# Scale and shift of the first layer's input, computed one half of the columns at a time

### What does this kernel compute?

```python
def modulate(x, g, shift, scale):
    return rms_norm(x, g) * (1 + scale) + shift

def sandwich_layer(x, ctx, c, c_ctx, mixer, ffn, last, w_mod, b_mod, g_pre_mix, ...):
    m_lat = jnp.split(jax.nn.silu(c)[:, None, :] @ w_mod + b_mod, N_MOD, axis=-1)   # w_mod: 1024 x 6144
    m_ctx = jnp.split(jax.nn.silu(c_ctx) @ w_mod + b_mod, N_MOD, axis=-1)
    y_lat, y_ctx = mixer(modulate(x, g_pre_mix, m_lat[0], m_lat[1]),
                         modulate(ctx, g_pre_mix, m_ctx[0], m_ctx[1]), last)         # h @ w_in: 1024 x 1536
    ...
```

### Which lines change?

`HEAD_COLS` gives the order in which blocks of 512 columns of `w_mod` are loaded: the scale's first half, the shift's first half, then the second halves. Each block takes two slots, of 512 rows each. The first slot of `w_in` (the first 512 rows of chunk 0) is loaded as the fifth slot, between the two halves. Each block has its own PSUM bank, its own copy, transposition and addition; the transposition became a matmul against eight columns of a constant (`C_SUM`). The four normalised token tiles have buffers of their own (`n_x`). TensorE does the first 512 rows of chunk 0 tile by tile, and between these tiles the rows of the second half of scale and shift, their two transpositions, and the token transpositions of the second half. The loads of `w_mod` for these blocks are 512 columns wide where they were 1024 wide. Constants of slot numbering and of counts are left out below.

```diff
+HEAD_COLS = (2, 0, 3, 1)
+HEAD_BANKS = (0, 1, 7, 6)
+HEAD_X_BANKS = ((2, 3, 4, 5), (2, 3, 7, 6))
+WIN_FIRST = 4
+def head_slot(x, half):
+    s = 2 * x + half
+    return s if s < WIN_FIRST else s + 1
+    for j in range(2):
+        out[j * COND // 2::COND, C_SUM + j] = 1.0
...
+                n_mod = sb("n_mod", [P, 2, KD, P], F32, s)
+                n_x = sb("n_x", [P, TILES, D], F32, s)
@@ loads
+            def fill_head(x):
+                for half in range(2):
+                    s = head_slot(x, half)
+                    dst = raw[:, s % RAW, :].rearrange("p (k n) -> p k n", n=N)
+                    src = a["e_w_mod"].rearrange("o (k p) n -> p (o k) n", p=P)[:, 4 * half:4 * half + 4,
+                                                                               HEAD_COLS[x] * N:(HEAD_COLS[x] + 1) * N]
+                    fill(s, [(dst[:, 0:2], src[:, 0:2]), (dst[:, 2:4], src[:, 2:4])])
-            fill_mods(0, 1)
-            fill_all(WIN0_S, a["e_w_in"], 3)
+            fill_head(0)
+            fill_head(1)
+            fill_projection(WIN_FIRST, a["e_w_in"], 0, 0)
+            fill_head(2)
+            fill_head(3)
+            for x in range(1, 6):
+                fill_projection(win_slot(x), a["e_w_in"], x // 2, x % 2)
@@ ScalarE
-            mod_copy(0, 0)
+            def head_copy(x):
+                act.wait_ge(*used(head_slot(x, 1)))
+                if x:
+                    act.wait_ge(mods["turned"], x)
+                act.activation(mod_row[:], ps[:, HEAD_BANKS[x], :], ACT.Copy).then_inc(mods["row"], 1)
+            def head_hi(half, i):
+                act.wait_ge(norms[0]["t1"], 4 * half + i + 1)
+                act.activation(hh[:, 4 * half:4 * half + 4, i * P:(i + 1) * P], n_mod[:, i % 2, 4 * half:4 * half + 4, :],
+                               ACT.Copy).then_inc(norms[0]["hi"], 1)
+            head_copy(0)
+            head_copy(1)
+            split_to(WIN_FIRST)
+            for i in range(3):
+                head_hi(0, i)
+            head_copy(2)
+            head_hi(0, 3)
+            head_copy(3)
             split_to(WIN0_S + 1)
-            norm_hi(norms[0], (0,), f_mod)
+            head_hi(1, 0)
+            head_hi(1, 1)
             split_to(WIN0_S + 2)
-            norm_hi(norms[0], (1, 2, 3), f_mod, 1)
+            head_hi(1, 2)
+            head_hi(1, 3)
@@ VectorE
+            def head_modulate(half, i):
+                e, j = 4 * half + i, i // LAT_TILES
+                dve.wait_ge(norms[0]["xt"], e + 1)
+                if i >= 2:
+                    dve.wait_ge(norms[0]["hi"], e - 1)
+                    dve.wait_ge(norms[0]["lo"], e - 1)
+                for kk in range(4):
+                    k = 4 * half + kk
+                    ins = dve.tensor_scalar(n_mod[:, i % 2, k, :], ps[:, HEAD_X_BANKS[half][i], kk * P:(kk + 1) * P],
+                                            coef_a[:, 0, 0, k, j:j + 1], mod[:, 0, k, j:j + 1], ALU.mult, ALU.add)
+                ins.then_inc(norms[0]["t1"], 1)
...
+            head_take(0)
+            head_coefficients(0)
+            head_take(1)
+            dve.wait_ge(mods["taken"], 2)
+            chain.wait()
+            head_modulate(0, 0)
+            split_to(WIN_FIRST)
+            head_lo(0, 0)
+            for i in range(1, TILES):
+                head_modulate(0, i)
+                head_lo(0, i)
+            head_take(2)
+            head_coefficients(1)
+            head_take(3)
+            dve.wait_ge(mods["taken"], 4)
             dve.wait_ge(st["coef0"], 1)
-            for i in range(TILES):
-                modulate(i)
-                if i == 0:
-                    split_to(WIN0_S)
-                split(i)
-                split_to(WIN0_S + 1 + (i > 0))
+            head_modulate(1, 0)
+            split_to(WIN0_S + 1)
+            head_lo(1, 0)
+            for i in range(1, TILES):
+                head_modulate(1, i)
+                head_lo(1, i)
+                if i == 2:
+                    split_to(WIN0_S + 2)
@@ TensorE
+            def head_rows(x, half):
+                s = head_slot(x, half)
+                pe.wait_ge(raw_landed[s % RAW], 32 * (s // RAW + 1))
+                for c in range(4):
+                    ins = pe.matmul(ps[COND * c:COND * (c + 1), HEAD_BANKS[x], :], cond[:, 4 * half + c, :],
+                                    raw[:, s % RAW, c * N:(c + 1) * N], start=(half == 0), stop=(half == 1))
+                ins.then_inc(slot_used, 1)
+            def head_turn(x):
+                pe.wait_ge(mods["row"], x + 1)
+                for b in range(4):
+                    ins = pe.matmul(ps[:, HEAD_BANKS[x], 8 * b:8 * b + 8], mod_row[:, b * P:(b + 1) * P],
+                                    const[:, C_SUM:C_ALL], start=True, stop=True)
+                ins.then_inc(mods["turned"], 1)
...
+            head_rows(0, 0)
+            head_rows(0, 1)
             pe.wait_ge(misc_loaded, 16 * 9)
...
+            for i in range(TILES):
+                pe.wait_ge(norms[0]["xn"], i + 1)
+                head_x(0, i)
+            head_rows(1, 0)
+            head_turn(0)
+            head_rows(1, 1)
+            head_turn(1)
+            head_rows(2, 0)
+            use(WIN_FIRST)
+            pe.wait_ge(norms[0]["lo"], 1)
+            head_tile(0, 0)
+            head_rows(2, 1)
             pe.wait_ge(st["vec"], 2)
-            mod_turn(0, 0)
-            norm(norms[0], 1, norm0_banks, f_tmp, 3)
+            head_rows(3, 0)
+            head_turn(2)
+            pe.wait_ge(norms[0]["lo"], 2)
+            head_tile(0, 1, (0, 1))
+            head_rows(3, 1)
+            head_tile(0, 1, (2, 3))
+            head_x(1, 0)
+            head_x(1, 1)
+            head_turn(3)
+            pe.wait_ge(norms[0]["lo"], 3)
+            head_tile(0, 2)
+            pe.wait_ge(mods["taken"], 3)
+            head_x(1, 2)
+            pe.wait_ge(mods["taken"], 4)
+            head_x(1, 3)
+            pe.wait_ge(norms[0]["lo"], 4)
+            head_tile(0, 3).then_inc(slot_used, 1)
+            use(win_slot(1))
+            for t in range(TILES):
+                pe.wait_ge(norms[0]["lo"], TILES + t + 1)
+                ins = head_tile(1, t)
+            ins.then_inc(slot_used, 1)
```

More of the change, by code:

```diff
@@ L82 @@
 C_E8 = C_TRI + P
-C_ALL = C_E8 + EXPERTS
+C_SUM = C_E8 + EXPERTS
+C_ALL = C_SUM + 8
 def shape_constants():
@@ L107, in shape_constants, with win_slot, done_no @@
     out[:, C_TRI:C_E8] = i[:, None] < i[None, :]
-    out[:, C_E8:C_ALL] = np.arange(EXPERTS)[None, :]
-    return out
+    out[:, C_E8:C_SUM] = np.arange(EXPERTS)[None, :]
+    for j in range(2):
+        out[j * COND // 2::COND, C_SUM + j] = 1.0
+    return out
+HEAD_COLS = (2, 0, 3, 1)
+HEAD_BANKS = (0, 1, 7, 6)
+HEAD_MORE = len(HEAD_COLS) - 1
+HEAD_X_BANKS = ((2, 3, 4, 5), (2, 3, 7, 6))
[3 more added lines that the diff above has]
+    return s if s < WIN_FIRST else s + 1
+def win_slot(x):
+    return WIN0_S + x if x else WIN_FIRST
 def mod_slot(g, k=0):
-    return KD * g + k if g == 0 else KD * g + 6 + k
+    return KD * g + 6 + k
 def is_mod(s):
-    return s < WIN0_S or WIN0_S + 6 <= s < WOUT0_S
+    return s != WIN_FIRST and s <= WIN0_S or WIN0_S + 6 <= s < WOUT0_S
+def done_no(s):
+    if s == WIN_FIRST:
+        return WIN0_S + 1
+    return s if WIN_FIRST < s <= WIN0_S else s + 1
 def split_no(s):
@@ L126, in split_slot @@
 def split_slot(n):
-    return n + WIN0_S if n < 6 else n + KD * MODS
+    return win_slot(n) if n < 6 else n + KD * MODS
 MOD_PARTS = [(0, range(KD)), (1, range(KD))] + [(g, range(4 * h, 4 * h + 4)) for g in range(2, MODS) for h in range(2)]
@@ L209, in build @@
                 vrow1 = sb("vrow1", [80, P], F32, s)
+            with ExitStack() as s:
+                n_mod = sb("n_mod", [P, 2, KD, P], F32, s)
+                n_x = sb("n_x", [P, TILES, D], F32, s)
             with ExitStack() as s:
@@ L313, in used @@
         def used(s, turns=0):
-            return slot_used, turns * RAW + s + 1
+            return slot_used, turns * RAW + done_no(s)
         even_plan = {"groups": 2 * TILES, "even": True}
@@ L441, in fill @@
                 if before >= 0 and is_mod(before):
-                    sp.wait_ge(slot_used, before + 1)
+                    sp.wait_ge(slot_used, done_no(before))
                 elif before >= 0:
@@ L673, in mod_copy @@
                 act.wait_ge(*used(mod_slot(g, ks[-1])))
-                if part:
-                    act.wait_ge(mods["turned"], part)
+                act.wait_ge(mods["turned"], HEAD_MORE + part)
                 act.activation(mod_row[:], ps[:, bank, :], ACT.Copy).then_inc(mods["row"], 1)
@@ L951, in mod_take @@
                 layer, n = g // (MODS // 2), 16 * (g % (MODS // 2))
-                dve.wait_ge(mods["turned"], part + 1)
+                dve.wait_ge(mods["turned"], HEAD_MORE + part + 1)
                 if ks[0]:
-                    dve.wait_ge(mods["taken"], part)
+                    dve.wait_ge(mods["taken"], HEAD_MORE + part)
```

(104 more changed lines are left out.)

### What did one profiled run look like?

The page is one execution under the profiler, slowest core; times in us unless marked ns, Lnnn a source line. Parts: engine busy times, 40 slices in busy tenths (PEclk is TensorE's granted clock), DMA queues, the critical chain, the costliest instruction groups (busy, mean ns, idle before and its releaser), DMA issues.

```text
span 1917.9 us, 25945 instructions
## 1 busy us (share of the span) xinstructions
PE 1827.0 (95%) x9352; PEld 1461.1 (76%) x9352; DVE 1345.5 (70%) x1138; ACT 1098.7 (57%) x1040; POOL 86.2 (4%) x118
## 2 busy tenths in 40 slices
PE   4999999999999999988899999999999999999997
PEld 1866577888788888756688888888888888888875
DVE  2576548545654462374688888888888888888877
ACT  3234546343533452244477777777777777777765
POOL 2010002100000000030100000000000000000100
PEclk8999999999999999999899999999999999999999
DMA  9456889955365544133599999999999999999993
GB/s 346 149 192 248 314 234 281 324 182 190 132 214 180 193 136 143 55 62 116 197 380 369 384 380 366 389 365 385 381 363 390 366 388 378 365 389 355 386 367 142
DMA packets 261829, 535.83 MB, mean 279 GB/s; under 512 B 34243, under 2 KB 79443, under 8 KB 261763
## 3 DMA queue, kind: packets, MB, share of 16 engines
q1 hardware_dynamic: 253424, 507.01, 73.9%
q0 software_dynamic: 8336, 27.95, 4.3%
HBM read 511.82 MB, written 23.07 MB: 279 GB/s over the span
## 4 chain that ended last, share of the span: by engine, by line
PE 89%; DVE 4%; ACT 2%; issue 2%; DMA 1%; SPq 0%; POOL 0%; DVEq 0%; ACTq 0%
PE ps L1438 26%; PE ps L1440 26%; PE ps L1439 26%; PE ps L1456 2%; PE ps L1643 2%; PE ps L1662 2%; DMA raw<-in_e_w_mod 1%; PE ps L1904 1%; PE ps L1617 1%; DVE wlo L939 1%; DVE neg_max L1073 1%; PE ps L1677 1%; PE ps L1483 0%; PE ps L1624 0%; PE ps L1563 0%
## 5 line engine op out<-in xcount | busy, mean ns | idle before, releaser
L939 DVE TENSOR_TENSOR wlo<-raw,whi 128x2048 fp32r<-128x2048 f32 x428 | 978.3, 2291 | 301.9 <-ACT whi L663 301.2
L663 ACT ACTIVATE whi<-raw 128x2048 fp32r<-128x2048 f32 x428 | 819.3, 1918 | 371.8 <-PE ps L1440 367.6
L1438 PE MATMUL ps<-whi,hh 128*128 128x512 f32 x1504 | 596.3, 396 | 13.6 <-DVE wlo L939 7.0
L1440 PE MATMUL ps<-wlo,hh 128*128 128x512 f32 x1504 | 588.8, 391 | 0.0
L1439 PE MATMUL ps<-whi,hl 128*128 128x512 f32 x1504 | 588.5, 391 | 0.0
L1438 PEld LDWEIGHTS ps<-whi,hh 128*128 128x128 f32 x1504 | 284.2, 189 | 73.1 <-DVE wlo L939 7.7
L1440 PEld LDWEIGHTS ps<-wlo,hh 128*128 128x128 f32 x1504 | 284.3, 189 | 60.4
L1439 PEld LDWEIGHTS ps<-whi,hl 128*128 128x128 f32 x1504 | 284.5, 189 | 56.8
L1438 PE MATMUL ps<-whi,m_hth 128*128 128x512 f32 x448 | 177.5, 396 | 1.9 <-DVE m_htl L1370 1.9
L1439 PE MATMUL ps<-whi,m_htl 128*128 128x512 f32 x448 | 177.5, 396 | 0.0
L1440 PE MATMUL ps<-wlo,m_hth 128*128 128x512 f32 x448 | 177.5, 396 | 0.0
(11 more groups left out here) (245 smaller groups left out, 1497.2 us busy)
## 6 DMA issues: line engine op xcount, KB each, us to landing
raw<-in_o_w_gate SPq DMA_DIRECT2D x224, 512.0 KB, 5.3
raw<-in_o_w_up SPq DMA_DIRECT2D x224, 512.0 KB, 5.7
raw<-in_o_w_down SPq DMA_DIRECT2D x224, 512.0 KB, 5.1
raw<-in_e_w_mod SPq DMA_DIRECT2D x48, 512.0 KB, 10.9
raw<-in_o_w_mod SPq DMA_DIRECT2D x48, 512.0 KB, 6.0
raw<-in_e_w_gate SPq DMA_DIRECT2D x44, 512.0 KB, 3.7
raw<-in_e_w_up SPq DMA_DIRECT2D x44, 512.0 KB, 4.7
raw<-in_e_w_down SPq DMA_DIRECT2D x44, 512.0 KB, 4.3
```

Of the source, the lines that this page charges most:

```text
L663: act.activation(whi[:, n % SPLIT, :], raw[:, s % RAW, :], ACT.Copy).then_inc(hi_ready, 1)
L939: dve.tensor_tensor(wlo[:, n % SPLIT, :], raw[:, s % RAW, :], whi[:, n % SPLIT, :].bitcast(F32), ALU.subtract).then_inc(lo_ready, 1)
L1438: pe.matmul(out, lh, rh, start=start, stop=False)
L1440: return pe.matmul(out, lh, rl, start=False, stop=stop)
```

### How fast was the old version?

| what | before |
|---|---|
| median of three runs | 1918.73 us (1918.71 to 1921.6) |
| the profiled execution's own time | 1919.6 us |
| its span in the trace | 1917.9 us |
| TensorE busy | 1827.0 us (95%) |
| VectorE, ScalarE busy | 1345.5 us (70%), 1098.7 us (57%) |
| chain that ended last | TensorE 89%, VectorE 4%, ScalarE 2%, DMA 1% |
| first matmul of a `w_in` product | at 45.93 us |
| last matmul of the third chunk | ends at 114.79 us |

### What was predicted before the run?

DMA was taken to bound the kernel until the first product, then almost gapless TensorE to 114.79 us. Starting 12.4 us earlier, less 7 us of interleaved work, gave net 5 us or a little less: 1914.0 us, range 1911.0 to 1917.5.

### What happened to the run time?

The edit hardly moved the run time (-0.24%).

The kernel became faster: a median of 1916.51 us against 1921.28 us of the kernel before, 20 runs of each; the ratio is 0.9976 with a 95% interval of 0.9969 to 0.9984, that is 4.6 us (3.1 to 6.0). The profiled execution of the changed kernel took 1912.18 us, one of its two shortest, so its span is not the measure of the gain.

What follows compares the result with a forecast made beforehand.

Steps and rivals of the forecast that it cites:

- the clock: At the first products: the low clock costs about the same as before, where 13 matmuls took 5.7 us at 0.50.
- the end: After the third chunk, at 114.79 us before: what is gained by then should reach the end nearly whole.
- The start: First product waits for five slots instead of nine and starts at about 33.5 us, 12.4 us earlier.
- the rows of the fourth slot: Before the first product: fourth slot lands near 25.6 us, with 0.15 us a slot for halved width; its rows take 1.1.
- handing over: Between the steps ahead of the first product: about 0.6 us.
- The work between the products: Rows 3.2, two transpositions 1.2, sixteen token transpositions 2, perhaps 0.5 of waiting: 7 us between the products.
- VectorE was ready in time: Between the products: VectorE's second half is ready just before TensorE asks.
- The sum: First product 12.4 us earlier, less 7 us of interleaved work, low clock unchanged: net 5 us or a little less.
- The strongest way to a loss: First half chunk: clock stays at 0.50, some 35 more matmuls take 0.44 instead of 0.225 us, costing 7.5 us; 1921 us.

Runs made afterwards that it cites:

- a second set: The changed kernel run again with no edit, against the kernel before: ratio 0.9979 (0.9968 to 0.9989), 4.0 us.

### Why was the prediction right, and where it was not?

The main cause: TensorE multiplies half of the first chunk while the rest of the scale and shift columns of `w_mod` still lands. From the rows of the first slot to the head transpositions behind the third chunk the kernel before takes 97.17 and 97.09 us in two traces, the changed one 90.81 and 90.58: 6.4 us less. With TensorE's order alone changed, so that no product starts before the second half is ready, that stretch is 97.42 us and the time is 1.0011 of before (0.9998 to 1.0024), though the halved modulation and the early weight slot are still there.

The early products act in two ways. They use TensorE while the loads run, and with them its clock is at 1.00 while the second half is prepared; without them it was at 0.50 from 34 to 47 us. When idle matmuls, whose results nobody uses, hold the clock at 1.00 in the order without early products, the stretch is 93.66 us and the time 0.9990 of before (0.9979 to 1.0001). So of the 6.7 us that the loss of the early products costs, 3.8 come by way of the clock and at most 3.0 are the overlap itself. What the halved modulation and the early weight slot are worth when the clock is held is not shown: that run is 3.4 us shorter than the kernel before, but no run holds the clock there without delaying the first product.

- The forecast was 4.7 us less, 1914.0 us for a kernel of 1918.73 (three runs); over 20 runs the kernel before has 1921.28 and the changed one 1916.51, 4.6 us less (ratio 0.9976, 0.9969 to 0.9984), and a second set gives 4.0. That the difference came out so close is in part luck, as two misses about cancel (see the clock and the end).
- The start. It was forecast that the first product would start at 33.5 instead of 45.93 us, behind the fourth slot, half a modulation, a weight split and half a token split. It started at 33.97 and 34.31, and the slots came every 2.70 us, so the sum was right. Two of its terms missed and cancelled: the rows of the fourth slot ran at 26.58 and not at 25.6 us, because TensorE was still at token transpositions, the rows of the third slot and a row transposition until then, and the 0.6 us put down for handing over hardly occurred, as VectorE went from the modulation (29.66) to the weight split (30.94) and the token split (33.14) without a pause.
- The work between the products: three slots of rows, two transpositions of the row and sixteen of tokens were put at 7 us with the waiting. The gaps that they leave between products, by the starts of their neighbours, sum to 6.4 us (2.86 + 1.08 + 1.69 + 0.79). With the clock held at 1.00 by idle matmuls in both kernels, the stretch from the first product to the head transpositions is 7.25 us longer in the changed one. VectorE was ready in time, with about 0.2 us of waiting at 61.5 us.
- The clock. The prediction let the low clock cost the same before and after and counted TensorE as almost gapless from the first product on. This is the step that missed, by 1.8 us, and not because of the clock. In the changed kernel the first 7 products run at 0.50 and cost about 1.5 us (3.12 us, where 7 at 1.00 take 1.59); with idle matmuls ahead of them 1.4 us came back. The kernel before loses 3.2 us behind its first product, however long the clock is low: in one trace 13 products were slow and TensorE waited 0.20 us for VectorE's split of the third token tile, in the other 7 were slow, as in the changed kernel, and it waited 1.37 us. Both went on 14.12 us behind the first product. So VectorE, not TensorE, set the pace there, and the change frees the products of that.
- The sum. The start is 11.8 us earlier (28.4 us behind the first rows became 16.6), the interleaved work costs 7.25, and 1.8 us less are lost behind the first product: 6.4 us, where the prediction had 12.4 less 7 and nothing for the third term.
- The strongest way to a loss was said to be a clock that stays at 0.50 through the interleaved work. It did not happen: from 37.2 to 45.9 us the clock is 1.00 and TensorE busy throughout. It is the order without early products that shows the danger: 0.50 from 34 to 47 us and rows of 1.93 us instead of 1.06.
- The end. It was said that 5 us or a little less would be gained at the end of the third chunk and reach the end nearly whole. The first number was too small, 6.4; the second statement isn't borne out, as the times show 4.0 to 4.6 us. Whether some 2 us are given back each time is open: from the head transpositions to the end of the span the two traces of before take 1803.3 and 1807.8 us, those of the changed kernel 1802.5 and 1805.8, and all eight traces lie between 1801.8 and 1807.8, in no order by kernel. Part of that spread is a wait of 1.1 us for the rest of `w_mod` that only one of the two traces of the changed kernel has. Another part is the clock, which falls at different places: from 114 to 154 us its mean is 0.96 in the first trace of before and 1.00 in the second, from 314 to 354 us 1.00 and 0.96, and 0.04 of 40 us is 1.6 us (an estimate). A spread of 6 us in single traces cannot show a regular loss of 2 us.

### What carries over to other kernels?

If a first product waits for a long sum over loaded weights, split the sum by the columns that it yields, load the first half and one weight tile of the product ahead of the rest, and, above all, let the matrix engine work on that half in the gaps of the loads; here the earlier readiness without such work won nothing (1.0011 of the time before). Put the work that prepares the second half between products, where it cost about 7 us against a start 12 us earlier. Look at which engine sets the pace behind the first product: before the change it was VectorE, for 14 us, and the start of the first product was not on the chain that ended last. Count the clock too: in both kernels TensorE stood at 0.50 when its products began, and it took idle matmuls or real products to hold it at 1.00 during the loads.

### What did the runs show of the hardware?

- A matmul of 32 by 512 in fp32 that writes partitions 0 to 31 took 0.86 us alone (nine records in 4.03 us, two to a matmul), at a granted clock of 1.00; the four of a slot, which write the four quarters of the partitions, took 1.06 us together (eight records). The Trainium skill, "TensorEngine Tiling (Array Packing)", Key Properties, says that different tiles of the array can load weights and multiply in parallel; the trace agrees, with 1.06 for four against 3.4 us for four one after another.
- Loads in rows of 2 KB (512 columns) move 386 GB/s in the changed kernel from 17.4 to 26.5 us; those in rows of 4 KB moved 409 in the same window of before. It is the same for `w_in` before (387 GB/s), whose rows lie 6 KB apart in HBM, and for `w_mod`, whose rows lie 24 KB apart. The Trainium skill, "DMA: Bandwidth & Descriptors", Specifications, gives 512 B as the least size for line rate; here 2 KB is still 6% below 4 KB.
- TensorE's granted clock fell to 0.50 (1.2 GHz) in the order without early products at about 34 us, after the engine had been busy for 13.0 of the 17 us up to there, with no pause above 1.7 us from the first rows of `w_mod` on; with the idle matmuls in that order it stayed at 1.00.
